# Ten raw weight slots in two rings, one load of the lists, and a hold on the weights of expert 4 and later

## The diff under test

- The raw slots go from 8 to 10 (two new ones in memory of their own) and the split slots from 6 to 5; attention's weights use the two regions together (`wide`).
- The ring is cut in two: w1 and w3 of an expert take pairs out of 8 raw slots and 4 split slots, w2 alternates between 2 raw slots and has one split slot (4).
- `w2` of expert b is split in step b+1, in the step of its own product (that of the last expert in its own step). ScalarE and VectorE split no w2 before the steps begin.
- SyncE's order is: pairs of experts 2, 1 and 3, w2 of expert 1, then the lists; then it waits until the gathered rows of expert 0 have landed; then pairs run four experts ahead and w2 is loaded in its turn (`whole`).
- The lists come by one DMA in place of six. Some semaphores are shared by both layers.

```diff
-SLOTS = 6
-RAW_SLOTS = 8
+SLOTS = 5
+RAW_SLOTS = 10
+PAIR_SLOTS = 8
...
+    PAIR_AT = (0, 1, 3, 4, 6, 7, 8, 9)
+    SINGLE_AT = (2, 5)
+
     def weight_unit(b, u):
 
-        k = 3 * (b.c - 3) + u
-        return (k % RAW_SLOTS, k % SLOTS), 3 * b.q + k // RAW_SLOTS + 1
+        if u < 2:
+            k = 2 * (b.c - 3) + u
+            return (PAIR_AT[k % 8], k % 4), 2 * b.q + k // 8 + 1
+        k = b.c - 3
+        split_at = 2 if b.is_last() else 4
+        return (SINGLE_AT[k % 2], split_at), 4 * b.q + k // 2 + 1
+
+    def pair_tails(b, u, piece):
+
+        return b.times(3 * PIECES, (-17 if b.is_first() else -19) + PIECES * u + piece)
+
+    def single_tails(b, piece):
+        return b.times(3 * PIECES, (-13 if b.is_last() else -9) + piece)
...
-            src = table[l].rearrange("(r b a) x -> r b a x", a=16, b=SPREAD)
-            for k in range(SPREAD):
-                sp.dma_start(lists[k:CAP:SPREAD].rearrange("p e k -> p (e k)"),
-                             src[bass.ds(rnd, 1), k].rearrange("r a x -> (r a) x")).then_inc(S[l]["lists"], 16)
+            src = table[l].rearrange("(r b a) x -> r a b x", a=16, b=SPREAD)
+            sp.dma_start(lists[0:CAP].rearrange("p e k -> p (e k)"),
+                         src[bass.ds(rnd, 1)].rearrange("r a b x -> (r a) b x")).then_inc(S[l]["lists"], 16)
...
                 for piece in range(PIECES):
-                    if not b.at(1) or u == 2:
-                        sp.wait_ge(S[l]["tail"], b.times(3 * PIECES, PIECES * (u - 16) + piece - 1))
+                    if u == 2:
+                        if b.at(1):
+                            sp.wait_ge(S[l]["tail"], 2 * PIECES + piece + 1)
+                        else:
+                            sp.wait_ge(S[l]["tail"], b.times(3 * PIECES, -21 + piece))
+                    elif b.at(3):
+                        sp.wait_ge(S[l]["tail"], PIECES * u + piece + 1)
+                    elif b.at(4) or not exact:
+                        sp.wait_ge(S[l]["tail"], b.times(3 * PIECES, -41 + PIECES * u + piece))
+                    elif not b.before(4):
+                        sp.wait_ge(S[l]["tail"], b.times(3 * PIECES, -43 + PIECES * u + piece))
                     expert_matrix(l, b.expert, u, slot, piece)
...
+                def whole(b):
+                    one(b, 2, first_round)
+                    pair(b.after(4), first_round)
+
+                if first_round:
+                    if l:
+                        sp.wait_ge(s_wo, TILES)
+                    pair(step(2), True)
+                    pair(step(1), True)
+                    pair(step(3), True)
+                    one(step(1), 2, True)
+                    store_sums(l, 0)
+                    load_lists(l, 0)
+                    store_sums(l, 1)
+                    sp.wait_ge(s_xg[l][0], 16)
+                    one(step(4), 0, True)
+                    store_sums(l, 2)
+                    store_sums(l, 3)
+                    sp.dma_start(tokens, c["tokens"]).then_inc(once["tokens"], 16)
+                    one(step(4), 1, True)
...
+                pair(step(5), first_round)
+                for n in range(2, 8):
+                    whole(step(n))
...
-            first_expert(2)
-            act.wait_ge(s["m2"], TILES)
-            for u in range(3):
+            first_expert(1)
+            for u in range(2):
                 slots, landed = weight_unit(Step(0, 5), u)
                 heads(slots, landed)
...
-                if valid(0) and not split_early(b):
+                if valid(-1) and not b.after(-1).is_last():
+                    n = b.after(-1)
+                    slot, landed = weight_unit(n, 2)
+                    act.wait_ge(s["m2"], n.times(1))
+                    for piece in range(PIECES):
+                        matrix_head(l, slot, landed, piece)
+                if b.is_last():
                     slot, landed = weight_unit(b, 2)
-                    act.wait_ge(s["m2"], b.times(1, -1))
+                    act.wait_ge(s["m1"], b.times(1))
...
                 if valid(1):
                     n = b.after(1)
+                    rows_tail(s["xhead"], n.times(1, 1), s["xtail"], n, CAP)
                     if n.at(0):
-
                         for u in range(2):
                             for piece in range(PIECES):
-                                matrix_tail(l, weight_unit(Step(0, 5), u)[0], piece, unit_count(b.after(2), u, piece))
-                    rows_tail(s["xhead"], n.times(1, 1), s["xtail"], n, CAP)
+                                matrix_tail(l, weight_unit(b.after(2), u)[0], piece, tails(b.after(2), u, piece))
...
                 if valid(0):
                     pe.wait_ge(s["xtail"], b.times(1, 1))
-                    pe.wait_ge(s["tail"], b.times(3 * PIECES, PIECES * (-12 + 3 + 2)))
+                    pe.wait_ge(s["tail"], pair_tails(b, 1, 1))
...
-                    pe.wait_ge(s["tail"], n.times(3 * PIECES, PIECES * (-12 + 3 + 3)))
+                    pe.wait_ge(s["tail"], single_tails(n, 1))
```

More of the change, by code:

```diff
@@ L93, in turns, with is_first, is_last @@
         return k * (8 // m) * self.q + k * ((self.c - 4) // m + 1)
+    def is_first(self):
+        return isinstance(self.expert, int) and self.expert == 0
+    def is_last(self):
+        return isinstance(self.expert, int) and self.expert == EXPERTS - 1
     def at(self, n):
@@ L146, in sem @@
         return ctx.enter_context(nc.semaphore(name))
-    raw = sb("raw", [P, SLOTS * UNIT])
+    raw = sb("raw", [P, 6 * UNIT])
+    with nc.sbuf_tensor("wide", [P, 2 * (SLOTS + 1) * UNIT], F32R) as wide:
+        pass
     split = sb("split", [P, 2 * SLOTS * UNIT], F32R)
+    raw_more = sb("raw_more", [P, 2 * UNIT])
     xT = sb("xT", [P, 2, 2, CHUNKS, P], F32R)
@@ L237, in build @@
     wqkv_raw = at(raw, 0, CHUNKS, QKV)
-    wqkv = split[:, :].rearrange("p (s c n) -> p s c n", s=2, c=CHUNKS)
+    wqkv = wide[:, :].rearrange("p (s c n) -> p s c n", s=2, c=CHUNKS)
     wo_raw = at(raw, 0, 3, D)
-    wo = split[:, 4 * UNIT:4 * UNIT + 2 * CHUNKS * D].rearrange("p (s c n) -> p s c n", s=2, c=CHUNKS)
+    wo = wide[:, 4 * UNIT:4 * UNIT + 2 * CHUNKS * D].rearrange("p (s c n) -> p s c n", s=2, c=CHUNKS)
     band_raw = at(raw, 3072, 2 * P)
@@ L249, in build @@
     bo = par[:, 2, :]
-    xT_late = split[:, 10 * UNIT:12 * UNIT].rearrange("p (b s c t) -> p b s c t", b=2, s=2, c=CHUNKS)
+    xT_late = split[:, 6 * UNIT:8 * UNIT].rearrange("p (b s c t) -> p b s c t", b=2, s=2, c=CHUNKS)
     def xT_of(b):
@@ L269, in raw_slot @@
     def raw_slot(slot):
-        if slot < SLOTS:
+        if slot < 6:
             return raw[:, slot * UNIT:(slot + 1) * UNIT]
-        return parf[:, 0:UNIT] if slot == SLOTS else work[:, 864:864 + UNIT]
+        if slot == 6:
+            return parf[:, 0:UNIT]
+        if slot == 7:
+            return work[:, 864:864 + UNIT]
+        return raw_more[:, (slot - 8) * UNIT:(slot - 7) * UNIT]
     def split_slot(slot):
@@ L320, in build @@
     s_moe_const = sem("s_moe_const")
-    per_layer = ("xp", "rows_even", "rows_odd", "logits", "order",
+    per_layer = ("rows_even", "rows_odd", "order",
                  "head", "tail", "xTready", "xhead", "xtail", "m1", "silu", "hidden", "hTready", "hhead",
-                 "htail", "m2", "yout", "entry", "blank", "table", "lists", "index", "over",
+                 "htail", "m2", "yout", "table", "lists", "index", "over",
                  "late_token", "ytail", "combined", "late_out", "summed",
@@ L326, in build @@
     S = [{n: sem(f"s_{n}{l}") for n in per_layer} for l in range(LAYERS)]
-    ONCE = ("tokens", "prob", "chosen", "ranked", "most", "split_over")
+    ONCE = ("xp", "logits", "entry", "blank", "tokens", "prob", "chosen", "ranked", "most", "split_over")
     once = {n: sem(f"s_{n}") for n in ONCE}
@@ L419, in y_bank, with tails @@
         return ps_y_last if late(n) and n.expert == EXPERTS - 1 else ps_y
+    PAIR_AT = (0, 1, 3, 4, 6, 7, 8, 9)
+    SINGLE_AT = (2, 5)
     def weight_unit(b, u):
-        k = 3 * (b.c - 3) + u
-        return (k % RAW_SLOTS, k % SLOTS), 3 * b.q + k // RAW_SLOTS + 1
+        if u < 2:
[8 more added lines that the diff above has]
+        return b.times(3 * PIECES, (-13 if b.is_last() else -9) + piece)
+    def tails(b, u, piece):
+        return pair_tails(b, u, piece) if u < 2 else single_tails(b, piece)
     block = ctx.enter_context(nc.Block())
@@ L478, in experts, with one @@
         def experts(l):
-            def one(b, u):
+            def one(b, u, exact):
                 (slot, _), _ = weight_unit(b, u)
@@ L490, in one, with pair, step @@
                     expert_matrix(l, b.expert, u, slot, piece)
+            def pair(b, exact):
+                one(b, 0, exact)
+                one(b, 1, exact)
             def one_round(rnd):
                 base = 8 * rnd
-                if isinstance(rnd, int):
-                    for n in range(1, 8):
-                        for u in range(3):
[L497 to L505, removed]
```

(97 more changed lines are left out.)

## What the kernel has to compute

```python
BATCH, SEQ, D_MODEL, DEPTH = 1, 512, 1024, 2
N_EXPERTS, TOP_K, D_EXPERT = 64, 8, 256

def _moe(x2, w_router, b_router, w1, w3, w2, ws1, ws3, ws2):
    scores = sigmoid(x2 @ w_router)
    ...                                   # group-limited choice: 4 of 8 groups, then 8 of 64 experts
    gate = gate / gate.sum(-1, keepdims=True) * ROUTED_SCALE
    for e in range(N_EXPERTS):            # the original sorts assignments into blocks of one expert each
        xb = x2[tokens_of(e)]
        hb = silu(xb @ w1[e]) * (xb @ w3[e])
        routed[tokens_of(e)] += (hb @ w2[e]) * gate[tokens_of(e), e]
    shared = (silu(x2 @ ws1) * (x2 @ ws3)) @ ws2
    return routed + shared

def reference(x, ...):
    for i in range(DEPTH):                # i = 0: pooling mixer; i = 1: sliding-window attention
        x = layer_norm(DEEPNORM_ALPHA * x + mix(x), ...)
        x = layer_norm(DEEPNORM_ALPHA * x + _moe(x, ...), ...)
    return x
```

## Baseline

| what | value |
|---|---|
| median of three runs | 1751.6 us |
| profiled execution, its own time | 1756.83 us |
| span of its trace | 1755.1 us |
| mean granted TensorE clock | 0.953 |
| PE busy | 1585.3 us, 90% |
| VectorE busy | 1398.9 us, 80% |
| ScalarE busy | 1201.0 us, 68% |
| GpSimd busy | 522.2 us, 30% |
| DMA traffic | 513.18 MB, mean 292 GB/s |
| expert weights, issue to landing (median of `raw` loads) | 13.8 us |

### One profiled run, no edit

The page is one execution under the profiler, slowest core; times in us unless marked ns, Lnnn a source line. Parts: engine busy times, 40 slices in busy tenths (PEclk is TensorE's granted clock), DMA queues, the critical chain, the costliest instruction groups (busy, mean ns, idle before and its releaser), DMA issues.

```text
span 1755.1 us, 26097 instructions
## 1 busy us (share of the span) xinstructions
PE 1585.3 (90%) x7868; PEld 1164.3 (66%) x7868; DVE 1398.9 (80%) x2112; ACT 1201.0 (68%) x1580; POOL 522.2 (30%) x501
## 2 busy tenths in 40 slices
PE   7779999999999999979889886999999998999995
PEld 7656766666666666657678774776666665666664
DVE  4858988888888888867577585889888887888886
ACT  4327888888888777761255432888888887877783
POOL 1642333332333333211000054233333322333322
PEclk9789999999999999989879988999999999999998
DMA  6678999999999999971030347899999999999994
GB/s 244 210 227 271 364 362 361 372 370 372 367 359 362 354 358 362 333 249 61 20 113 1 127 146 228 281 365 369 374 368 369 369 360 356 354 354 362 350 330 139
DMA packets 154675, 513.18 MB, mean 292 GB/s; under 512 B 28787, under 2 KB 30643, under 8 KB 154560
## 3 DMA queue, kind: packets, MB, share of 16 engines
q1 hardware_dynamic: 122016, 437.55, 66.8%
q0 software_dynamic: 32576, 74.64, 17.1%
HBM read 485.73 MB, written 59.90 MB: 311 GB/s over the span
## 4 chain that ended last, share of the span: by engine, by line
PE 22%; DMA 17%; DVE 9%; issue 5%; ACT 2%; POOL 1%; SPq 0%; ACTq 0%; POOLq 0%; DVEq 0%
PE psum L1568 16%; DMA raw<-in_expert_w 11%; DVE split L1107 5%; DMA work<-in_expert_w 2%; DMA par<-in_expert_w 2%; PE psum L1574 1%; PE psum L1886 1%; DVE xT L1118 1%; POOL table L660 1%; ACT xT L770 1%; PE psum L1859 1%; PE psum L1810 1%; ACT split L764 1%; PE psum L1873 1%; DVE xn L1291 0%
## 5 line engine op out<-in xcount | busy, mean ns | idle before, releaser
L1568 PE MATMUL psum<-split,xT 128*96 128x512 f32 (+1 forms) x3624 | 886.2, 401 | 12.7 <-DVE xn L1141 4.4
L1568 PEld LDWEIGHTS psum<-split,xT 128*96 128x96 f32 (+1 forms) x3624 | 599.8, 169 | 250.3 <-DVE split L1107 15.7
L1107 DVE TENSOR_TENSOR split<-raw,split 128x1024 fp32r<-128x1024 f32 x588 | 693.9, 1219 | 52.2 <-ACT split L764 50.2
L764 ACT ACTIVATE split<-raw 128x1024 fp32r<-128x1024 f32 x588 | 591.9, 1054 | 81.5 <-DMA raw<-in_expert_w 80.7
L703 POOL DMA_INDIRECT sums<-xn,work x124 | 186.3, 1503 | 770.0 <-ACT xn L913 465.4
L1568 PE MATMUL psum<-split,hT 128*96 128x512 f32 (+1 forms) x1584 | 388.2, 393 | 5.4 <-DVE hT L1128 3.2
L1568 PEld LDWEIGHTS psum<-split,hT 128*96 128x96 f32 (+1 forms) x1584 | 257.4, 163 | 113.7 <-DVE hT L1128 3.8
L1118 DVE TENSOR_TENSOR xT<-psum,xT 128x384 fp32r<-128x384 f32 (+1 forms) x280 | 146.2, 564 | 79.4 <-ACT xT L770 79.0
L913 ACT ACTIVATE xn<-psum,work 96x1024 f32<-96x1024 f32 x124 | 137.6, 1110 | 102.7 <-PE psum L1568 102.1
L770 ACT ACTIVATE xT<-psum 128x768 fp32r<-128x768 f32 (+1 forms) x140 | 115.5, 825 | 85.9 <-PE psum L1574 81.4
L673 POOL COPY work<-work 96x1 int32 (+1 forms) x128 | 126.7, 990 | 0.2
(11 more groups left out here) (167 smaller groups left out, 1220.0 us busy)
## 6 DMA issues: line engine op xcount, KB each, us to landing
raw<-in_expert_w SPq DMA_DIRECT2D x576, 512.0 KB, 13.8
par<-in_expert_w SPq DMA_DIRECT2D x96, 512.0 KB
work<-in_expert_w SPq DMA_DIRECT2D x96, 512.0 KB
raw<-in_shared_w SPq DMA_DIRECT2D x12, 512.0 KB, 6.9
raw<-in_attn_wqkv SPq DMA_DIRECT2D x8, 768.0 KB, 7.6
rows<-work POOLq DMA_DIRECT2D x8, 512.0 KB, 3.3
sums<-xn SPq DMA_DIRECT2D x8, 512.0 KB, 7.3
xn<-sums POOLq DMA_DIRECT2D x8, 512.0 KB, 4.8
```

The costliest lines, as they stand in the source:

```text
L764: act.activation(split_slot(split_at)[:, 0, cols], raw_slot(raw_at)[:, cols], ACT.Copy).then_inc(S[l]["head"], 1)
L1107: dve.tensor_tensor(w[:, 1, cols], raw_slot(slots[0])[:, cols], w[:, 0, cols].bitcast(F32), ALU.subtract).then_inc(S[l]["tail"], 1)
L1568: mm = pe.matmul(out_ap, stationary(a), moving(b), start=first and k == 0, stop=last and k == len(PASSES) - 1)
```

## On the chip

The kernel now needs 0.54% more time.

The changed kernel takes 1760.12 us, the median of four runs (1758.68 to 1763.14), against 1751.09 us of the kernel before beside it: ratio 1.0054, 95% interval 1.0037 to 1.0071. It is slower by about 9 us. Timed a second time it gave 1759.86 us, ratio 1.0059 (1.0032 to 1.0085).

The account below looks back on a forecast made before the run. The prediction took the weight loads to bound the late steps and idle TensorE the start of each layer; gains less give-backs were put at 4 to 8 us a layer, about 13 us in all, giving 1739 us, range 1728 to 1751.

Parts of the forecast that it names:

- The profile's limit: Late in each layer the expert steps go at the pace of the weights, at a DMA share of 1.03.
- the start: Ahead of each layer's first expert: one list load saves some 3 us, and the first product starts about 7 us sooner.
- The sum: All terms together: 4 to 8 us saved a layer, about 13 us over two layers.
- The failed step: Late steps: w2 three pairs later in the queue, some three steps left after the last starved w2, gives back about 2 us.
- the first gather: Ahead of the first expert: takes 3 to 4 us instead of 7.81 with the weights of expert 4 held back.
- the gather of expert 2: Gathers of experts 2 and 3 still wait behind stores and weights, which may give back 2 us more.
- The weight stream: One more raw unit in flight and slots freed sooner bring the saturated stream forward by 5 to 8 us a layer.
- The way to the other side: Single w2 split slot: TensorE waits 0.2 us in each of 128 steps, 26 us; about 1765 us; slower had chance 0.10.

## Review

### Why the prediction was wrong

The forecast was 1739 us; the kernel takes 1760 us and was 1751 us. The profile's limit was named rightly and the start was read rightly but for a detail (the list loads start 0.63 us apart; 0.57 us is how long one takes). The sum failed in the size of one term and in what the start is worth.

**The main cause.** The change loses time by the order in which it queues the weights. In the steps the DMA share is 1.03 from about 150 to 740 us (to 720 with the change) and from about 1110 to 1690 us. The end of a layer is then set by how many bytes have to have landed before a given step may go on. The change loads w1 and w3 four experts ahead and w2 only two steps ahead, so w2 stands in the queue behind matrices that are needed much later: w1 and w3 lie ready for 17 to 20 us, and w2 is split in the moment it lands. At the same expert about 2.4 MB more have passed than before (113.4 MB against 110.7 at expert 24, 461.2 against 458.7 at expert 48 of layer 1), which is 6.6 us a layer at the 361 GB/s of the steps. With nothing changed but that the pair of three experts ahead stands behind each w2 from expert 16 on, the bytes fell back to 111.2 MB and 459.1 MB and the kernel took 1753.05 us, against 1760.12 and 1759.86 us. That is 7 of the 9 us, shown by a run. The Trainium skill says under "DMA: Bandwidth & Descriptors", "Queues, rings and completion order", that each DMA engine takes its descriptors in the order of the ring; the traces agree: matrices whose last pieces were issued at 426.6, 431.7 and 434.0 us had landed at 444.8, 448.7 and 451.2 us, in the order of their issue, and the middle one was the w2 that ScalarE waited for.

**The failed step.** The prediction said that w2 comes three pairs later in the queue than its own pair, that some three steps remain after the last starved w2, and that this "gives back about 2 us". The mechanism was there and the size was wrong: 6.6 us a layer. It was taken as a matter of a layer's last steps. But it holds in every step from the first one that waits for weights, at expert 12 in layer 0 and 16 in layer 1, where the kernel before first waits at about 15 and 23. The sum itself isn't worked out in full either: its terms (7 us for the start, 5 to 8 for the weight stream, less 2 for w2 and 2 for the gathers) make 8 to 11 us a layer, and it went on with 4 to 8 without saying which of them overlap.

**The start: right in its parts, wrong in its worth.** The lists did come sooner, the first gather took 3.28 and 4.64 us where 3 to 4 were estimated, and the silu behind the first product came 11.7 and 6.9 us sooner in the two layers where 7 was forecast (some 2 of the 11.7 stood there before it). But the gather of expert 2, behind the stores of the sums, was forecast to give back 2 us and gave back 5.5 and 6.5 (13.0 and 14.0 us from the first silu to the second, 7.5 before). In layer 1 the hold (SyncE's wait for the rows of expert 0 ahead of the weights of expert 4) has a part in it, as the last two of those stores stand behind it: the second silu came 12.4 to 16.7 us after the first in the traces of all five runs with the hold, and 7.5 us after it in both without, the kernel before and the changed kernel with the hold taken out. And the sooner start as such was worth nothing that can be measured: the kernel before with only the one list load and the hold took 1752.37 us, against 1752.43 (ratio 0.9984 to 1.0021, so a gain of up to 3 us isn't excluded).

**The weight stream was ahead, as forecast in layer 0 and less in layer 1.** At 200 us 54.2 MB had landed against 50.8, which is 9 us of stream where 5 to 8 were forecast; at 600 us the lead was 2.3 MB, or 6.4 us. That loading w1 and w3 far ahead (the far pairs) is worth something at the start of a layer is shown by taking it away as well: with the nearer order from expert 2 on the kernel took 1758.35 us, some 5 more than with that order from expert 16 on only, though the two traces differ by 1 us. In layer 0 the lead and the 2.4 MB that the order costs almost cancel, and the last silu comes 2.3 us sooner in one trace and 1.0 us later in the other. In layer 1 the lead was 1.2 MB at 1600 us, or 3.3 us, less than the cost, and the last silu is 3.0 us late (1.7 in the second trace).

**What wasn't forecast: the border of the layers.** Attention's first weights are issued at 756.5 us in place of 753.3, although the steps are ahead, which fits with w2 being split later, and the reload of the sums beside them takes 12.30 us (7.97 in the second trace) in place of 5.97. The 2.3 us of layer 0 end there. This is read from the traces and wasn't tried by itself; no more was the layer's end after the last silu, which takes 32.9 us where it took 31.3.

**The way to the other side.** The prediction held that if the kernel came out slower, then by TensorE's waiting in every step for the one split slot of w2, 0.2 us in each. That is not it: a step that waits for no weights still takes 9.5 us, and the order alone brings back 7 of the 9 us with that slot in place.

What remains open: 2 us of the 9, and whether the hold has a part in them (without it the kernel took 1758.06 us, with an interval that overlaps). The traces of the two kernels also differ by only 4.6 us of the 9, so they show the mechanism and not its full size.

### What to carry to other kernels

Where the weights' stream is the limit, count the bytes that have to have landed before a step can go on. A buffer that loads one kind of operand further ahead than another doesn't add slack, it puts the nearer operand behind the farther one in the same queue. Here deep prefetch paid, by the medians, at the start, where the DMA engines weren't full yet, and cost in the saturated part, where the order of issue should be the order of use. And a sooner first product was worth nothing measurable here: ask how far it moves the stream.

### What the runs showed of the hardware that was not expected

- The first gather of layer 1 (96 rows) took 7.72 and 7.81 us beside fresh weight loads and 4.64 us with them held back; that of expert 2 took 8.12 us beside the far pairs and 3.51 us with fewer weights beside it; and the reload of the sums 12.30 and 7.97 us beside attention's weights in place of 5.97. In "DMA: Bandwidth & Descriptors", "Queues, rings and completion order", the Trainium skill says that each DMA engine takes turns between the rows of queues packet by packet; the traces fit with that, as the gather, on GpSimd's queue, is slowed and not held until SyncE's loads are through: in the kernel before a gather ran from 300.6 to 307.5 us, while weights issued at 293.5 us, ahead of it, landed at 308.8.
- In the saturated steps (300 to 700 and 1300 to 1690 us, both kernels) a 512 KB load landed, by the profile's account, a median of 15.0 to 17.2 us after its issue, and up to 23.6 us, so two steps of 10 us are a thin lead for a matrix; the first matrix of layer 0 (issued from 41.3 us on) had landed after 5.4 us.
